# Hybrid encoder layer: three plain f32 feature tiles in the first projection stage instead of four, with three reorderings behind it

**Profile.** One profiled execution on the slowest core, in us unless ns is written; L12 is line 12 of the kernel. 1 busy time (PEld: TensorE's weight loads), 2 busy tenths in 40 slices (PEclk: granted clock), 3 DMA queues, 4 the chain that ended last, 5 costly groups with the idle time before them and its releaser, 6 DMA issues.

```text
span 1570.6 us, 15767 instructions
## 1 busy us (share of the span) xinstructions
PE 1203.4 (77%) x4657; PEld 431.6 (27%) x4657; DVE 1133.6 (72%) x2633; ACT 700.4 (45%) x1978; POOL 618.7 (39%) x570
## 2 busy tenths in 40 slices
PE   5999998897997998887766766676666666666665
PEld 3676564433432322222211111111111111111110
DVE  6889557888778686766677777777777777777754
ACT  4434424556556454444344444444444444344433
POOL 1533203334444445444444443434444434444440
PEclk9999998999999999899996666667666667676776
DMA  9952418999999999999999999999999999999994
GB/s 360 356 214 107 182 34 324 426 416 421 426 426 396 427 426 427 426 425 426 427 427 426 427 427 426 427 427 426 427 427 427 426 426 428 427 426 426 427 427 197
DMA packets 88550, 603.72 MB, mean 384 GB/s; under 512 B 10128, under 2 KB 10416, under 8 KB 19344
## 3 DMA queue, kind: packets, MB, share of 16 engines
q0 software_dynamic: 74880, 545.29, 82.5%
q1 hardware_dynamic: 13424, 57.16, 9.6%
q10 hardware_dynamic: 160, 0.26, 0.1%
HBM read 599.78 MB, written 2.11 MB: 383 GB/s over the span
## 4 chain that ended last, share of the span: by engine, by line
DMA 36%; PE 27%; DVE 25%; ACT 8%; issue 3%; POOL 1%; ACTq 0%; DVEq 0%; SPq 0%; POOLq 0%
DMA arena<-in_uv,arena 34%; PE ps L1291 10%; DVE arena L1761 9%; PE ps L1186 3%; PE ps L1232 2%; DVE arena L1421 2%; ACT L808 2%; ACT L801 2%; PE ps L940 2%; PE ps L995 2%; POOL arena L580 1%; PE ps L1218 1%; ACT arena L819 1%; DVE arena L1727 1%; ACT arena L812 1%
## 5 line engine op out<-in xcount | busy, mean ns | idle before, releaser
L1291 PE MATMUL ps<-arena 128*64 128x512 f32 x2048 | 715.4, 798 | 331.6 <-ACT arena L819 330.8
L580 POOL DMA_INDIRECT arena<-in_uv,arena x512 | 556.0, 1086 | 799.1 <-PE ps L1291 703.5
L1761 DVE CUSTOM_DVE_ANT_0 arena<-arena 128x1024 f32<-128x1024 f32 x512 | 624.7, 1225 | 318.4 <-DMA arena<-in_uv,arena 314.3
L808 ACT ACTIVATE arena<-arena 128x1 f32<-128x1 f32 x512 | 102.7, 201 | 632.8 <-DVE arena L1761 632.1
L1291 PEld LDWEIGHTS ps<-arena 128*64 128x64 f32 x2048 | 130.8, 165 | 790.2 <-ACT arena L819 703.8
L819 ACT ACTIVATE arena<-arena 128x64 f32<-128x64 f32 x512 | 178.0, 348 | 48.3 <-ACT arena L812 1.1
L812 ACT ACTIVATE arena<-arena 128x1 f32<-128x1 f32 x512 | 150.7, 294 | 18.6
L1232 PE MATMUL ps<-arena 128*128 128x384 f32 x256 | 116.7, 548 | 0.0
L1232 PEld LDWEIGHTS ps<-arena 128*128 128x128 f32 x256 | 40.5, 194 | 89.7 <-issue 85.8
L1186 PE MATMUL ps<-arena 128*128 128x512 f32 x128 | 64.1, 607 | 0.0
L1421 DVE CUSTOM_DVE_ANT_0 arena<-arena 128x1024 f32<-128x1024 f32 x48 | 62.5, 1358 | 2.0 <-DMA arena<-in_ada 1.8
(11 more groups left out here) (251 smaller groups left out, 1167.5 us busy)
## 6 DMA issues: line engine op xcount, KB each, us to landing
arena<-in_ada SPq DMA_DIRECT2D x16, 1024.0 KB, 6.2
arena<-in_wpq SPq DMA_DIRECT2D x28, 512.0 KB, 7.8
arena<-in_win SPq DMA_DIRECT2D x18, 512.0 KB, 7.1
arena<-in_ada POOLq DMA_DIRECT2D x8, 1024.0 KB, 9.3
arena<-in_uv,arena POOLq DMA_INDIRECT x512, 21.6
arena<-in_wout SPq DMA_DIRECT2D x2, 2048.0 KB, 9.5
arena<-in_x SPq DMA_DIRECT2D x7, 512.0 KB, 7.9
out_y<-arena SPq DMA_DIRECT2D x14, 128.0 KB, 8.5
```

Of the source, the lines that this page charges most:

```text
L580: g.indirect_dma_start(ring[slot], None, uv_d, bass.IndirectOffsetOnAxis(ap=eidx[:, n % 4, c, j:j + 1], axis=0),).then_inc(rows_in[slot], 16)
L808: tell(a.activation(agelu[:, n % 4, j, c:c + 1], adot[:, n % 4, j, c:c + 1], ACT.Gelu), gelu_done)
L1291: last = mm(ps[half * HALF:(half + 1) * HALF, 2 * (t % 2) + c], dg[:, m % 4], rows[:, D + half * 512:D + (half + 1) * 512], start=(n % PH ...
L1761: v.tensor_tensor_reduce(out=rows, in0=rows, in1=twice[t][:, c], scale=1.0, scalar=0.0, op0=ALU.mult, op1=ALU.add, accum_out=adot[:, n % 4 ...
```

**Timings so far.**

| what | before |
|---|---|
| median of 3 runs | 1574.29 us (1572.24 to 1574.41) |
| the profiled execution | 1572.38 us |
| its span | 1570.6 us |
| granted TensorE clock, mean | 0.826 |
| busy: PE, DVE, ACT, POOL | 1203.4, 1133.6, 700.4, 618.7 us |

**Reference program.**

```python
mod = (c_act @ w_ada[l] + b_ada[l])[:, None, :]
sh1, sc1, gt1, sh2, sc2, gt2 = jnp.split(mod, 6, axis=-1)
h = rmsnorm(x, g_pre_mix[l]) * (1.0 + sc1) + sh1
y = token_mixer(h, ...)          # proj = h @ w_in, split in cq, ckv, k_rope_raw, qg, kg, vg, gl_fwd, gl_bwd, r
x = x + gt1 * rmsnorm(y, g_post_mix[l])
h = rmsnorm(x, g_pre_ffn[l]) * (1.0 + sc2) + sh2
y = peer(h, ...)                 # top-16 of 16384 experts for each of 8 heads
x = x + gt2 * rmsnorm(y, g_post_ffn[l])
```

**Change tried.** The first stage makes three tiles in plain f32 from a repacked weight block; the fourth tile becomes a split tile like those behind it, so ScalarE rounds and GpSimd subtracts one more weight block. The exponents of decays 2 and 3 on ScalarE move from behind units 1 and 3 to behind units 5 and 9. The last modulation reductions and their finishing operations move ahead of the gates on VectorE. At the end of tile 0 VectorE sums the heads of token tile 1 earlier, and adds the shift of tile 0's rows between the two halves of the first top-k. The waits on counters follow the new tile numbers.

```diff
--- before.py
+++ after.py
@@ -58,6 +58,7 @@
 NCONST = K_IOTA + TOPK
 
 IN_TILES = 10
+FIRST = 3
 IN_CHUNKS = IN_TILES + 8
 
 
@@ -180,6 +181,7 @@
         xn = at(O_E + D, NT, D)
         ada = at(O_ADA, 4, 2, D)
         wring = at(O_W, 8, 1024)
+        first_weights = at(O_W, KD, FIRST * P)
         wqup, wkvup = at(O_UP, 3, 6, P), at(O_UP + 3072, 2, 1024)
         h1T = at(O_H1T, KD, SEQ)
         latT = at(O_LAT, 5, SEQ)
@@ -417,7 +419,7 @@
 
             def load_win(n):
                 if n >= 8:
-                    sp.wait_ge(lat_done, 1 if n < 11 else n - 7)
+                    sp.wait_ge(lat_done, FIRST if n < 11 else n - 7)
                 sp.dma_start(wring[:, n % 8], win_d[:, n, :]).then_inc(win_in[n % 8], 16)
 
             sp.dma_start(cols, cols_d).then_inc(cols_in, 16)
@@ -527,8 +529,8 @@
                     pool.wait_ge(ada_used, 2 * (n - 3))
                 g.dma_start(ada[:, n % 4], ada_d[:, n, :, :]).then_inc(ada_in[n % 4], 16)
 
-            for n in range(4, IN_CHUNKS):
-                pool.wait_ge(w_hi, n - 3)
+            for n in range(FIRST, IN_CHUNKS):
+                pool.wait_ge(w_hi, n - FIRST + 1)
                 link(g.tensor_tensor(wlo[n % 8], wring[:, n % 8], whi[n % 4].bitcast(f32), ALU.subtract), w_lo)
 
             def decayed_keys(i):
@@ -619,7 +621,7 @@
             def split_weights(n):
 
                 act.wait_ge(win_in[n % 8], 16 * (n // 8 + 1))
-                if 8 <= n < 14:
+                if 7 <= n < 14:
                     act.wait_ge(lat_done, n - 3)
                 elif 14 <= n < 17:
                     act.wait_ge(gate_chunk, n - 13)
@@ -627,6 +629,7 @@
                     act.wait_ge(rg_done, NT)
                 tell(a.activation(whi[n % 4], wring[:, n % 8], ACT.Copy), w_hi)
 
+            split_weights(3)
             split_weights(4)
             split_weights(5)
             for i in range(5):
@@ -694,8 +697,8 @@
                 if u == 5:
                     act.wait_ge(mods_turned, 1)
                     tell(a.activation(mod_rows, ps[0:32, 4, 0:P], ACT.Copy), mod_rows_ready)
-                if u in (1, 3):
-                    decays(2 + u // 2)
+                if u in (5, 9):
+                    decays(2 + u // 8)
 
             scale = (NOPE + ROPE) ** -0.5
 
@@ -934,10 +937,9 @@
                         last = nc.tensor.transpose(ps[:, 4 + k, t * P:(t + 1) * P],
                                                    xn[:, t, (k + 4) * P:(k + 5) * P], ident)
                     last.then_inc(xT_done, 1)
-                pe.wait_ge(win_in[k // 2], 16)
-                w = wring[:, k // 2].rearrange("p (k m) -> p k m", k=2)
-                for i in range(4):
-                    last = mm(ps[:, i], w[:, k % 2, i * P:(i + 1) * P], h1T[:, k], start=(k == 0),
+                pe.wait_ge(win_in[(FIRST * P * (k + 1) - 1) // 1024], 16)
+                for i in range(FIRST):
+                    last = mm(ps[:, i], first_weights[:, k, i * P:(i + 1) * P], h1T[:, k], start=(k == 0),
                               stop=(k == KD - 1), skip_group_check=True)
                     if k == KD - 1:
                         last.then_inc(lat_done, 1)
@@ -949,22 +951,24 @@
                 return [w.rearrange("p (k m) -> p k m", k=kt) for w in (whi[n % 4], wlo[n % 8])]
 
             def proj_tile(i):
-                pe.wait_ge(w_hi, i - 3)
-                pe.wait_ge(proj_act, i - 3)
+                pe.wait_ge(w_hi, i - FIRST + 1)
+                if i > FIRST:
+                    pe.wait_ge(proj_act, i - 3)
                 hi, lo = parts(i, KD)
                 for k in range(KD):
-                    if i == 4:
+                    if i == FIRST:
                         pe.wait_ge(h1_hi, k + 1)
                     mm(ps[:, i % 4], hi[:, k], h1hi[k], start=(k == 0), stop=False)
                 for k in range(KD):
-                    if i == 4:
+                    if i == FIRST:
                         pe.wait_ge(h1_lo, k + 1)
                     mm(ps[:, i % 4], hi[:, k], h1lo[k], start=False, stop=False)
-                pe.wait_ge(w_lo, i - 3)
+                pe.wait_ge(w_lo, i - FIRST + 1)
                 for k in range(KD):
                     last = mm(ps[:, i % 4], lo[:, k], h1hi[k], start=False, stop=(k == KD - 1))
                 last.then_inc(lat_done, 1)
 
+            proj_tile(3)
             proj_tile(4)
             proj_tile(5)
             proj_tile(6)
@@ -1451,7 +1455,7 @@
                 if k < KD - 1:
                     dve.wait_ge(rows_used, k + 1)
                 else:
-                    dve.wait_ge(lat_done, 4)
+                    dve.wait_ge(lat_done, FIRST)
                 tell(v.tensor_tensor(h1lo[k], h1T[:, k], h1hi[k].bitcast(f32), ALU.subtract), h1_lo)
 
             dve.wait_ge(pos_in, 16)
@@ -1495,7 +1499,15 @@
                 dve.wait_ge(z_done, i + 1)
                 tell(v.tensor_scalar(gate[:, i], ps[:, i], cols[:, COL_BG + i:COL_BG + i + 1], None, ALU.add),
                      z_read)
-            reduce_mods(16, 22)
+            reduce_mods(16, 24)
+            dve.wait_ge(ada_used, N_MOD)
+            rest = slice(2 * KD, N_MOD)
+            link(v.tensor_tensor(mod[:, rest], mod[:, rest], cols[:, rest], ALU.add))
+            link(v.tensor_tensor(mod[:, GT1:GT1 + KD], mod[:, GT1:GT1 + KD], cols[:, COL_GQM:COL_GQM + KD], ALU.mult))
+            link(v.scalar_tensor_tensor(out=mod[:, SC2:SC2 + KD], in0=mod[:, SC2:SC2 + KD], scalar=1.0,
+                                        in1=cols[:, COL_GPF:COL_GPF + KD], op0=ALU.add, op1=ALU.mult))
+            link(v.tensor_tensor(mod[:, GT2:GT2 + KD], mod[:, GT2:GT2 + KD], cols[:, COL_GQF:COL_GQF + KD], ALU.mult),
+                 mods_ready)
             for i in range(4):
                 dve.wait_ge(gate_exp, i + 1)
                 link(v.scalar_tensor_tensor(out=gate[:, i], in0=gate[:, i], scalar=0.0, in1=soft[:, i],
@@ -1524,16 +1536,6 @@
             running_sums(1)
             running_sums(2)
             running_sums(3)
-            reduce_mods(22, 24)
-            dve.wait_ge(ada_used, N_MOD)
-            rest = slice(2 * KD, N_MOD)
-            link(v.tensor_tensor(mod[:, rest], mod[:, rest], cols[:, rest], ALU.add))
-            link(v.tensor_tensor(mod[:, GT1:GT1 + KD], mod[:, GT1:GT1 + KD], cols[:, COL_GQM:COL_GQM + KD], ALU.mult))
-            link(v.scalar_tensor_tensor(out=mod[:, SC2:SC2 + KD], in0=mod[:, SC2:SC2 + KD], scalar=1.0,
-                                        in1=cols[:, COL_GPF:COL_GPF + KD], op0=ALU.add, op1=ALU.mult))
-            link(v.tensor_tensor(mod[:, GT2:GT2 + KD], mod[:, GT2:GT2 + KD], cols[:, COL_GQF:COL_GQF + KD], ALU.mult),
-                 mods_ready)
-
             dve.wait_ge(vg_done, NT)
             dve.wait_ge(proj_act, IN_TILES)
             decayed_queries(0)
@@ -1609,19 +1611,26 @@
             for i in range(2):
                 carry_states(i, 1, 7)
 
-            def mix_heads(t):
-
-                og = ps[:, t % 2].rearrange("p (h v) -> p h v", h=GLA_H)
-                mix = gmix[t % 2].rearrange("p (h v) -> p h v", h=GLA_H)
+            def sum_heads(t):
+
                 dve.wait_ge(gsq_ready, t + 1)
                 link(v.tensor_reduce(gss[:, t], gsq.rearrange("p (h v) -> p h v", h=GLA_H), AX.X, ALU.add),
                      gss_ready)
+
+            def scale_heads(t):
+
+                og = ps[:, t % 2].rearrange("p (h v) -> p h v", h=GLA_H)
+                mix = gmix[t % 2].rearrange("p (h v) -> p h v", h=GLA_H)
                 dve.wait_ge(gsd_ready, t + 1)
                 link(v.reciprocal(grstd[:, t], gsd[:, t]))
                 if t >= 2:
                     dve.wait_ge(mixT_done, t - 1)
                 link(v.tensor_tensor(mix, og, grstd[:, t].unsqueeze(2).to_broadcast([P, GLA_H, DV]), ALU.mult))
                 link(v.tensor_tensor(gmix[t % 2], gmix[t % 2], rg[:, t], ALU.mult), mix_ready)
+
+            def mix_heads(t):
+                sum_heads(t)
+                scale_heads(t)
 
             def norm_y(t):
                 b0 = out_banks(t)
@@ -1642,13 +1651,18 @@
                     tell(v.tensor_scalar(scaled_ident, ident, rstdb[:, 0:1], None, ALU.mult), x1_ready)
                 link(v.scalar_tensor_tensor(out=h2[t], in0=resid[t], scalar=rstdb[:, t:t + 1], in1=bcast[:, 1],
                                             op0=ALU.mult, op1=ALU.mult))
-                if t == 0:
-                    dve.wait_ge(h2T_done, 1)
-                    for d in range(4, KD):
-                        ins = v.tensor_scalar(h2T[:, d, 0:P], ps[:, out_banks(0) + 1, (d - 4) * P:(d - 3) * P],
-                                              mod[:, SC2 + d:SC2 + d + 1], mod[:, SH2 + d:SH2 + d + 1], ALU.mult, ALU.add)
-                    tell(ins, h2T_evac)
+                if t:
+                    shift_rows(t)
+
+            def shift_rows(t):
                 link(v.tensor_tensor(h2[t], h2[t], bcast[:, 2], ALU.add), h2_ready)
+
+            def shift_turned():
```

(20 more changed lines are left out.)

**Predicted.** No single engine was taken as the bound: DMA carries the gathers at the end, which start only after the mixing stages. 7.1 + 2 + 2.5 + 1.3 = 12.9 us gained, so 1561.5 us, range 1556 to 1567.

**After the run.** About level: a run takes 0.27% less time than it did.

The changed kernel takes 1570.74 us (median of 8 runs, 1566.92 us the fastest) against 1573.68 us for the kernel before in the same comparison. The ratio is 0.9973 with a 95% interval of 0.9964 to 0.9983, which is 4.2 us (2.7 to 5.7). Forecast were 12.9 us. One of the eight runs, of 1867.38 us at a granted clock of 0.547, is left out of the ratio; without it the median is 1569.84 us.

The account below looks back on a forecast made before the run.

Parts of the forecast that it names:

- first stage: Mixing stage at the start: eight f32 records fewer, 6.9 us, so three tiles end near 44.2 us, from 51.1 us.
- the release of the gate projection: VectorE behind the first stage: 6.9 us ahead, it releases TensorE near 82 us, from 88.67 us; TensorE ready near 84.3 us.
- strongest counter-case: GpSimd's extra subtraction and earlier reductions stall VectorE, later decays and rows delay gathers: near 1578 us; chance of slower 0.02.
- the 7.1 us forecast up to the gate projection: First-stage sum: 4.4 us from TensorE near 84.3 us, plus 2.7 us from the gate projection without half rate.
- The full rate: Gate projection's first 24 records, 8.60 us before: TensorE no longer idles ahead of them, no half rate, 2.7 us gained.
- The modulation sums: Middle: sums of 4.68 us leave the stretch ahead of the unit copies' release at 153.7 us; about 2 us gained.
- The exponents: Middle: exponents of 0.52 us each leave the gap in which TensorE waits for a bank; about 2.5 us gained.
- The end of tile 0: ScalarE sat behind the head sums for 3.64 us, the first query copy behind it; query path gains about 1.3 us.

**Why the gain was a third of the forecast.**

**The main cause: GpSimd and VectorE held each other up.** Forecast were 12.9 us, 4.2 us came. The forecast let VectorE follow the first stage, ended 6.9 us earlier, and reach the release of the gate projection as much earlier, with TensorE ready at 84.3 us. The first stage did end at 44.0 us instead of 51.1 us. But GpSimd, which makes the remainder of the weights, now has one block more and works from 42.5 to 53.3 us without a break, just when VectorE makes the remainder of the last row blocks. The eight row blocks in the changed kernel (least, median and largest length in ns, view of that tile):

```profile
L1459 DVE TENSOR_TENSOR h1lo<-arena,h1hi x8: 683/688/2892, 39.6 to 48.2; 128x512 fp32r<-128x512 f32 x8
```

A block of 0.69 us takes up to 2.89 us, and GpSimd's four take 2.69 us each for 2.39 us beside an idle VectorE. In the kernel before, five of the row blocks took 3.10 us while GpSimd was idle, and the last was made just before GpSimd's next block (timeline of before):

```profile
51.17 0.69 DVE L1455 TENSOR_TENSOR h1lo<-arena,h1hi 128x512 fp32r<-128x512 f32 x1 [2.74 <-PE ps L940]
51.85 2.61 POOL L532 TENSOR_TENSOR wlo<-arena,whi 128x1024 fp32r<-128x1024 f32 x1 [4.01 <-ACT whi L628]
52.24 2.51 DVE L1459 TENSOR_SCALAR arena<-arena 128x512 f32<-128x512 f32 x1
...
88.67 0.80 PE L995 MATMUL ps<-whi,h1hi 128*128 128x512 f32 x1 [2.80 <-DVE arena L1475]
```

So the earlier end moved these blocks out of a quiet stretch into a busy one. VectorE released the gate projection's banks at 85.6 us, not 82 us. TensorE waited 2.8 us for the blocks, ran slower behind it, and finished its tiles at 89.8 us instead of 84.3 us; that is the step of the forecast that failed. It had named a stall of VectorE by GpSimd's extra subtraction as its strongest counter-case, but put it into the sum at nothing. The stall came; it ate most of the first stage's gain and not the whole, and the later exponents and rows did not delay the gathers. Of the 7.1 us forecast up to the gate projection 2.0 us came, all of them from its full rate (5.45 us for the first 24 records instead of 8.60 us), less a start 1.2 us later. That is 5.1 of the 8.4 us between the forecast's 12.9 us and the 4.5 us by which the first gather was early.

That it is GpSimd was shown by taking its subtractions for tiles 3 to 9 away (ScalarE wrote other data in their place, so the result is not the layer's): the gate projection began at 84.81 us, the first gather was issued 12.7 us earlier than before, and the time fell by 10.1 us (8.2 to 12.1). That a better place for the same subtractions is not enough was shown by holding them back until the row blocks were made: TensorE no longer waited for the blocks, but VectorE then spent 2.5 us on steps of 0.43 us, released the gate projection at 88.85 us, and the time was 0.9975 of before, as with the whole change (0.9973). The Trainium skill, SBUF — State Buffer, section "Who interferes with whom", states that a VectorE instruction with two SBUF inputs contends with a GpSimd instruction that reads SBUF; by that rule the trace agrees, 0.69 us for the subtraction of two SBUF blocks alone and up to 2.89 us beside GpSimd. With both, GpSimd's wait and VectorE's reductions 8 to 11 behind the rotation, TensorE went from its tiles to the gate projection at 84.81 us without a wait, and the time was 6.9 us under before (4.9 to 9.0).

The subtractions were not taken out of the kernel before, where VectorE lost time beside them as well: a step of 0.43 us took 2.51 us at 52.24 us, and TensorE, through with its tiles at 85.9 us, waited 2.80 us for VectorE. So the 10.1 us are not what the change lost by them. An estimate from these rows: with no wait for VectorE the kernel before could begin the gate projection at 85.9 us, so of the 3.9 us between 88.67 and 84.81 us about 1.1 us belong to the three tiles and 2.8 us to VectorE's lateness, which was there before.

**The full rate was won once and lost once.** The forecast gave 2.7 us for the gate projection no longer starting at half rate; 3.15 us came, which is also what its own rows give (8.60 us less 24 records of 0.227 us). Part of it is the execution's: with the reorderings alone the same records behind nearly the same wait (2.7 us for 2.80 us) took 7.12 us. But behind it, around the four small matmuls of the decay gates (a contraction of 32 rows), the granted clock fell in both kernels, and in the changed one it fell earlier. Busy time and clock of TensorE in two-microsecond stretches, first of before, then of after, then of the three reorderings alone:

```profile
118.00:120.00 2.00, 2.00 (x5) 0.66 0.00 0
120.00:122.00 2.00, 2.00 (x6) 0.50 0.00 0
122.00:124.00 2.00, 2.00 (x10) 0.99 0.40 74
```

```profile
118.00:120.00 2.00, 2.00 (x6) 0.50 0.00 0
120.00:122.00 2.00, 2.00 (x6) 0.50 0.27 57
122.00:124.00 2.00, 2.00 (x8) 0.76 0.86 324
```

```profile
118.00:120.00 2.00, 2.00 (x10) 1.00 0.00 0
120.00:122.00 2.00, 2.00 (x11) 1.00 0.35 61
```

0.50 is 1.2 GHz, 1.00 is 2.4 GHz. From the small gate matmuls to the first up-projection unit it took 27.1 us before, 28.7 us after, and 25.5 us in the kernel with the reorderings alone (by the timelines), where TensorE runs the same work as in the kernel before. So 1.6 us of the lead went here in this execution. Whether that belongs to the change or to the execution stays open: the kernel with the three tiles alone had the same slow stretch, the kernels with GpSimd held back (with and without VectorE's reductions moved), with its subtractions taken away, and with the reorderings alone had none, and no kernel was profiled more than once.

**The modulation sums: 1.4 us for 2, and hardly additional to the three tiles.** The forecast moved them ahead of VectorE's gates so that they no longer hold up the copies of the first up-projection units. Before, the unit copies waited for VectorE until 153.7 us, while TensorE had its four banks full since 152.8 us. With the sums ahead of the gates ScalarE copied the first unit at 148.2 us and TensorE ran through. The gain ends where TensorE's own work begins: before, TensorE had waited 0.9 and 0.3 us there, with a small transposition between. The reorderings alone gained the same 1.4 us here. But with the three tiles alone, the sums left where they were, unit 4 began at 152.79 us, because VectorE was 1.6 us earlier (sums at 146.61 us for 148.20 us); with both it began at 152.59 us, only 0.2 us before that.

**The exponents: right in kind, mis-sized, 1.1 us for 2.5.** ScalarE's exponents had stood between the copies that free TensorE's banks. From unit 4 to unit 8 TensorE needs 5.15 and 1.88 us, 7.03 us in all; before it took 8.12 us. Only what went beyond TensorE's own work was on the chain. With the three tiles alone, the exponents left in place, it took 8.12 us as before.

**The end of tile 0: right, 1.6 us for 1.3.** Before, the query copy stood in ScalarE's queue behind a root that waited for VectorE's head sums. With the sums earlier it waits for the query alone, and the lead grows from 2.9 to 4.5 us. With the reorderings alone the same stretch gained 1.6 us too, once the 1.5 us of its slow records (below) are taken off.

**Alone and together.** The three tiles alone took 0.9993 of before (0.9984 to 1.0001); the three reorderings alone took 0.9982 (0.9972 to 0.9992). So by these ratios the reorderings carry the larger part of the 4.2 us; the intervals don't say how much the tiles add. The profiles have to be read with care here. With the three tiles alone the first gather was issued at 246.38 us, with no lead, but the kernel had been 1.6 us ahead up to 191 us and lost that in 40 records of TensorE at a granted clock down to 0.50 (6.32 us for 4.70 us). With the reorderings alone the same records took 6.24 us; in the kernel before and with the whole change they ran at 1.00, though all four came out of the same wait of 1.7 us. So this looks like a loss of the two executions and no price of either part; with one profile of each kernel that is not shown.

That a lead before the gathers reaches the end is supported by the medians, but its size is not shown: 4.5 us at the first gather stand beside 4.2 us in time and 12.7 us beside 10.1 us, but 5.7 us beside 2.8 us for the reorderings alone and 6.8 us beside 3.9 us with GpSimd held back. Within the two profiled executions 4.5 us became 0.5 us (1572.38 to 1571.91 us). From the first gather to the end of the span the seven profiles took between 1323.5 and 1329.8 us; what makes this spread stays open.

**What to carry to other kernels.**

Before work is moved to an earlier time, look at what the other engines do at that time, and price each operation by its length in such company, not by its shortest: here 0.69 us became 2.89 us and a step of 0.43 us became 2.5 us. When a wait is taken off one engine, count the gain only up to the next engine's own work (1.1 us of 2.5 us for the exponents), and test a cause by taking the suspected work away and not only by moving it, since moved contention costs the same elsewhere.

**What the runs showed of the hardware.**

- VectorE and GpSimd: beside GpSimd's subtraction of 128x1024 (2.4 to 3.5 us each) a VectorE operation of 0.43 us with a single input in SBUF took 2.5 us, one of 0.69 us up to 2.89 us, and a reduction of 1.22 us took 3.4 us; a product with one input in PSUM, at 87.93 us in the kernel before, kept its 0.69 us beside GpSimd. With the subtractions for tiles 3 to 9 gone, the steps of the angles and the reductions from 44 to 82 us kept their short lengths.
- TensorE's granted clock fell to 0.50 around matmuls with a contraction of 32 rows in three of seven profiles, although the engine was busy in all of the stretch, and around 190 us, behind a wait of 1.7 us, in two of the seven. The first 24 records of the gate projection took 8.60, 7.12 and 7.35 us in three kernels' profiles, behind waits of 2.8, 2.7 and 3.8 us. One profile is not enough to price a stretch at half rate.
